# The step-size projection of a state-space mixer as one 32-column product, with its functions and some parameter loads moved

## What was changed

The 16 weight columns of the step sizes are split by GpSimd into a high and a low half, side by side, 32 columns, and are held while the high and the low activations (512 columns) pass. VectorE adds the two halves of the result, and a second, small product with `part_of` (ones that add rows h and h + 16) sums the parts and turns the result by tokens. This second product stands behind XBC4. Exp moves behind the opening of XBC4's convolution and Ln behind that of XBC5, with the silus of XBC3 to XBC5 behind Ln; the last VectorE part (`dt_finish`) stands ahead of XBC5's taps. In the first layer the row parameters and constants are loaded behind the seventh and eighth weight groups and not behind the fifth and sixth.

```diff
--- before.py
+++ after.py
@@ -169,8 +169,8 @@
         rstd = sb("rstd", [P, TT])
         rstd_all = sb("rstd_all", [P, S])
         yrstd = sb("y_rstd", [P, TT])
-        sm = sb("small", [P, 408])
-        eps = sm[:, 407:408]
+        sm = sb("small", [P, 424])
+        eps = sm[:, 423:424]
 
         PJ = ctx.enter_context(nc.psum_tensor("psum", [P, 8, 512], f32))
         PS = PJ[:, 0:5, :]
@@ -213,6 +213,9 @@
         bmx, bnm, bsm, brr = [small(2) for _ in range(4)]
         ssq = small(2 * TT)
         head_of, low_row = small(8), small(1)
+        part_of = small(16)
+        dtw_r = both[:, A_XG[0] + 4, :, :].rearrange("p h t -> p (h t)")[:, 0:256].rearrange("p (k n) -> p k n", k=KD)
+        dt_parts, dt_summed = pB[0:32, 1, :], quarter(3)[0:32, 768:1024]
         y_right = lambda tt: tmp[:, tt * 512:(tt + 1) * 512]
         squared = lambda c, tt: h32[:, 4 * c + 2 * tt:4 * c + 2 * tt + 2, :].rearrange("p k t -> p (k t)")
         half = lambda c: slice(c * 512, (c + 1) * 512)
@@ -462,12 +465,19 @@
 
             def scan_params(i):
 
-
-                if i:
-                    sp.wait_ge(step("mg_ready"), i * PAIRS)
-                    sp.sem_inc(loads_cleared, 1)
+                sp.wait_ge(step("mg_ready"), i * PAIRS)
+                sp.sem_inc(loads_cleared, 1)
+                step_weights_in(i)
+                row_params(i)
+
+            def step_weights_in(i):
+
                 lay = bass.ds(i, 1)
                 sp.dma_start(dtw[:, :, :], C["w_in"][lay, :, 3584:3600].rearrange("a (k p) n -> p (a k) n", p=P)).then_inc(step("dtw_in"), 16)
+
+            def row_params(i):
+
+                lay = bass.ds(i, 1)
                 sp.dma_start(rows1[:, :], C["rows_1"][lay, :].to_broadcast([P, NR1])).then_inc(step("rows_in"), 16)
 
             def mixer_params(i):
@@ -514,13 +524,15 @@
                         load(1, i, n, weight_source(1, i, g))
                     if i == 0:
                         if n == 4:
-                            scan_params(0)
-                            for dst, name in ((tri, "c_tri"), (amask, "c_amask")):
-                                sp.dma_start(dst[:, :], C[name]).then_inc(const_in, 16)
+                            step_weights_in(0)
+                        elif n == 6:
+                            row_params(0)
+                            sp.dma_start(tri[:, :], C["c_tri"]).then_inc(const_in, 16)
+                        elif n == 7:
+                            sp.dma_start(amask[:, :], C["c_amask"]).then_inc(const_in, 16)
                             sp.dma_start(rope[:, :, :, :].rearrange("p a b c -> p (a b c)"), C["c_rope"]).then_inc(const_in, 16)
-                        elif n == 5:
                             mixer_params(0)
-                        elif n == 6:
+                        elif n == 8:
                             bias_store()
                     if i + 1 < LAYERS and g["name"] == "UP4":
                         scan_params(i + 1)
@@ -553,12 +565,21 @@
 
         @block.gpsimd
         def _(pool):
+            def step_weights(pool, i):
+
+                pool.wait_ge(step("dtw_in"), i * 16 + 16)
+                pool.wait_ge(group_done, count(1, i, 2))
+                nc.gpsimd.tensor_copy(dtw_r[:, :, 0:16], dtw[:, :, :])
+                pool.drain()
+                nc.gpsimd.tensor_tensor(dtw_r[:, :, 16:32], dtw[:, :, :], dtw_r[:, :, 0:16].bitcast(f32), ALU.subtract).then_inc(step("dtw_split"), 1)
+
             nc.gpsimd.memset(tmp[:, 0:P], 1.0 / D).then_inc(setup, 1)
             pool.wait_ge(setup, 1)
             nc.gpsimd.tensor_copy(ones_r[:, :], tmp[:, 0:P]).then_inc(setup, 1)
             nc.gpsimd.memset(eps, EPS).then_inc(setup, 1)
             nc.gpsimd.memset(bias_row[:, 0:P], 0.0).then_inc(setup, 1)
             for i in range(LAYERS):
+                step_weights(pool, i)
                 pool.wait_ge(step("run_split"), i + 1)
                 nc.gpsimd.tensor_tensor(run_rows.rearrange("p (h t) -> p h t", t=P), bc(run_part, [P, 8, P], 1),
                                         bc(head_of, [P, 8, P], 2), ALU.mult).then_inc(step("run_rows"), 1)
@@ -758,13 +779,18 @@
             def norm_spread(b, i, which):
                 spread("rstd_ready", layer(b, i) * 2 + (which + 1), rstd, "rstd_spread")
 
+            def dt_products(i):
+
+                pe.wait_ge(step("dtw_split"), i + 1)
+                for k in range(KD):
+                    last = mm(dt_parts, dtw_r[:, k, :], both[:, A_H + k, :, :], start=k == 0, stop=k == KD - 1)
+                last.then_inc(step("dt_banks"), 1)
+
             def dt_proj(i):
-                pe.wait_ge(step("dtw_in"), i * 16 + 16)
+                pe.wait_ge(step("dt_summed"), i + 1)
                 for c in range(TT):
-                    for k in range(KD):
-                        last = mm(pC[:, 256 + 16 * c:272 + 16 * c], h32[:, k, c * P:(c + 1) * P], dtw[:, k, :],
-                                  start=k == 0, stop=k == KD - 1)
-                last.then_inc(step("dt_proj"), 1)
+                    last = mm(pC[:, 256 + 16 * c:272 + 16 * c], dt_summed[:, c * P:(c + 1) * P], part_of[0:32, :], start=True, stop=True)
+                last.then_inc(step("dt_banks"), 1)
 
             def scan_open(i, c):
 
@@ -915,7 +941,7 @@
 
             for i in range(LAYERS):
                 after = dict(
-                    XBC3=lambda: dt_proj(i),
+                    XBC3=lambda: dt_products(i), XBC4=lambda: dt_proj(i),
                     QK1=lambda: scan_open(i, 0), QK2=lambda: scan_rows(i, 0, 0),
                     V0=lambda: (scan_state(i, 0), scan_out(i, 0, 0), scan_rows(i, 0, 1)),
                     Z0=lambda: (scan_state(i, 1), scan_out(i, 0, 1)), Z1=lambda: scan_open(i, 1), Z2=lambda: scan_rows(i, 1, 0),
@@ -1143,13 +1169,13 @@
 
                 def dt_exp():
                     act.wait_ge(step("rows_in"), i * 16 + 16)
-                    act.wait_ge(step("dt_abs"), i + 1)
-                    A(dte, dta, ACT.Exp, scale=-1.0).then_inc(step("dt_exp"), 1)
-                    A(aexp, row("alog"), ACT.Exp).then_inc(step("a_exp"), 1)
+                    act.wait_ge(step("dt_inputs"), i * 2 + 1)
+                    A(dte, dta, ACT.Exp, scale=-1.0).then_inc(step("dt_functions"), 1)
+                    A(aexp, row("alog"), ACT.Exp).then_inc(step("dt_functions"), 1)
 
                 def dt_ln():
-                    act.wait_ge(step("dt_one"), i + 1)
-                    A(dtl, dtu, ACT.Ln).then_inc(step("dt_ln"), 1)
+                    act.wait_ge(step("dt_inputs"), i * 2 + 2)
+                    A(dtl, dtu, ACT.Ln).then_inc(step("dt_functions"), 1)
 
                 def xbc_silu(n):
                     act.wait_ge(step("xbc_conv"), i * 6 + n + 1)
@@ -1218,8 +1244,8 @@
 
                 early = dict(GA2=qk_copy, BB1=yc_high)
                 after = dict(
-                    XBC1=lambda: xbc_silu(0), XBC2=lambda: xbc_silu(1), XBC3=lambda: (xbc_silu(2), dt_exp()),
-                    XBC4=lambda: (xbc_silu(3), dt_ln()), XBC5=lambda: (xbc_silu(4), xbc_silu(5)),
+                    XBC1=lambda: xbc_silu(0), XBC2=lambda: xbc_silu(1), XBC3=lambda: xbc_silu(2),
+                    XBC4=dt_exp, XBC5=lambda: (dt_ln(), xbc_silu(3), xbc_silu(4), xbc_silu(5)),
                     QK2=lambda: (lam_exp(), rows_exp(0, 0)), V0=lambda: rows_exp(0, 1),
                     Z2=lambda: rows_exp(1, 0), GV0=lambda: rows_exp(1, 1), GV1=gm_square, GU0=qk_square,
                     GU1=lambda: small_root(i, "qk_sums", qs, 64, "qk_root"),
@@ -1618,23 +1644,33 @@
                     V.tensor_reduce(low_row, dtu[:, 0:16].rearrange("p (j r) -> p r j", r=4)[:, 1, :], AX.X, ALU.add)
                     ordered()
 
+                def dt_sum():
+
+                    if i == 0:
+                        dve.wait_ge(ident_in, 16)
+                        V.tensor_reduce(part_of, ident.rearrange("p (j h) -> p h j", h=16), AX.X, ALU.add)
+                    dve.wait_ge(step("dt_banks"), i * 2 + 1)
+                    V.tensor_copy(dt_summed, dt_parts[:, 0:S])
+                    ordered()
+                    TTo(dt_summed, dt_parts[:, S:2 * S], dt_summed, ALU.add).then_inc(step("dt_summed"), 1)
+
                 def dt_abs():
                     if i == 0:
                         head_marks()
-                    dve.wait_ge(step("dt_proj"), i + 1)
+                    dve.wait_ge(step("dt_banks"), i * 2 + 2)
                     dve.wait_ge(step("rows_in"), i * 16 + 16)
                     TTo(dtx.rearrange("p (c h) -> p c h", c=TT), pC[:, 256:288].rearrange("p (c h) -> p c h", c=TT),
                         bc(row("dtb"), [P, TT, 16], 1), ALU.add)
                     ordered()
-                    STT(dta, dtx, -1.0, dtx, ALU.mult, ALU.max).then_inc(step("dt_abs"), 1)
+                    STT(dta, dtx, -1.0, dtx, ALU.mult, ALU.max).then_inc(step("dt_inputs"), 1)
 
                 def dt_one():
-                    dve.wait_ge(step("dt_exp"), i + 1)
```

(11 more changed lines are left out.)

## What the kernel has to compute

```python
h = rmsnorm(x, attn_norm_g[layer])
proj = h @ w_in[layer]
gm_u, gm_v, ssm_z, ssm_xbc, ssm_dt, da_q, da_k, da_v, gates = split_cols(proj, IN_SIZES)
...
def mamba2_mixer(z, xbc, dt_raw, conv_w, conv_b, dt_bias, a_log, d_skip, norm_g):
    bsz, s = z.shape[:2]
    xbc = jax.nn.silu(causal_dwconv(xbc, conv_w, conv_b))
    xs, bm, cm = split_cols(xbc, (SSM_INNER, SSM_GROUPS * SSM_STATE, SSM_GROUPS * SSM_STATE))
    dt = jax.nn.softplus(dt_raw.astype(jnp.float32) + dt_bias.astype(jnp.float32))
    y = ssd_scan(xs.reshape(bsz, s, SSM_HEADS, SSM_HEAD_DIM), dt, a_log,
                 bm.reshape(bsz, s, SSM_GROUPS, SSM_STATE),
                 cm.reshape(bsz, s, SSM_GROUPS, SSM_STATE), d_skip)
    return rmsnorm(y * jax.nn.silu(z), norm_g)
```

## Baseline

| | before |
|---|---|
| median of three runs | 1842.04 us |
| profiled execution | 1842.17 us, span 1840.4 us |
| TensorE busy | 1826.8 us (99%) |
| TensorE weight loads busy | 1608.5 us (87%) |
| VectorE busy | 1334.7 us (73%) |
| ScalarE busy | 1026.5 us (56%) |
| GpSimd busy | 4.7 us |
| chain that ended last | TensorE 96%, VectorE 2%, ScalarE 1%, VectorE's queue 1% |
| HBM read | 327.33 MB, 178 GB/s over the span |

### Its profile

One profiled execution on the slowest core, in us unless ns is written; L12 is line 12 of the kernel. 1 busy time (PEld: TensorE's weight loads), 2 busy tenths in 40 slices (PEclk: granted clock), 3 DMA queues, 4 the chain that ended last, 5 costly groups with the idle time before them and its releaser, 6 DMA issues.

```text
span 1840.4 us, 26763 instructions
## 1 busy us (share of the span) xinstructions
PE 1826.8 (99%) x10766; PEld 1608.5 (87%) x10766; DVE 1334.7 (73%) x1893; ACT 1026.5 (56%) x1218; POOL 4.7 (0%) x10
## 2 busy tenths in 40 slices
PE   8999999999999999999999999999999999999998
PEld 8888889998888888899988888898888888889887
DVE  6868887986686887798656555679956555578974
ACT  5657645655465674465545456465544456556543
POOL 0000000000000000000000000000000000000000
PEclk9999999999999999999999999999999999999999
DMA  9876656555887765555565566465555556555553
GB/s 212 192 159 156 178 171 199 192 183 187 162 170 157 171 165 180 188 183 184 182 196 179 170 193 204 161 203 186 183 186 189 166 185 204 172 167 187 192 179 103
DMA packets 253315, 330.15 MB, mean 179 GB/s; under 512 B 25796, under 2 KB 165328, under 8 KB 253192
## 3 DMA queue, kind: packets, MB, share of 16 engines
q1 hardware_dynamic: 252928, 328.10, 61.1%
q10 hardware_dynamic: 264, 0.35, 0.1%
HBM read 327.33 MB, written 1.09 MB: 178 GB/s over the span
## 4 chain that ended last, share of the span: by engine, by line
PE 96%; DVE 2%; ACT 1%; DVEq 1%; DMA 0%; issue 0%; SPq 0%; ACTq 0%
PE psum L597 20%; PE psum L609 16%; PE psum L611 16%; PE psum L610 16%; PE psum L673 12%; PE psum L675 5%; PE psum L700 4%; PE psum L672 1%; PE psum L732 1%; DVEq L1445 1%; DMA w_raw<-in_w_in 0%; PE psum L816 0%; PE psum L943 0%; PE psum L980 0%; PE psum L960 0%; PE psum L967 0%
## 5 line engine op out<-in xcount | busy, mean ns | idle before, releaser
L416 ACT ACTIVATE w_hi<-w_raw 128x2048 fp32r<-128x2048 f32 (+2 forms) x310 | 575.8, 1858 | 289.4 <-PE psum L611 269.7
L408 DVE TENSOR_TENSOR w_low<-w_raw,w_hi 128x1024 fp32r<-128x1024 f32 (+1 forms) x310 | 372.8, 1203 | 261.0 <-ACT w_hi L416 252.7
L609 PE MATMUL psum<-w_hi,act 128*128 128x512 f32 x1280 | 505.3, 395 | 0.0
L611 PE MATMUL psum<-w_hi,act 128*128 128x512 f32 x1280 | 498.9, 390 | 0.0
L610 PE MATMUL psum<-w_low,act 128*128 128x512 f32 x1280 | 498.4, 389 | 0.0
L597 PE MATMUL psum<-act,w_hi 128*128 128x256 f32 x2112 | 384.6, 285 | 0.0
L409 DVE TENSOR_TENSOR w_low<-w_raw,w_hi 128x1024 fp32r<-128x1024 f32 (+2 forms) x310 | 363.0, 1171 | 0.0
L597 PEld LDWEIGHTS psum<-act,w_hi 128*128 128x128 f32 x2112 | 330.5, 192 | 2.0 <-issue 1.4
L673 PE MATMUL psum<-act,w_hi 128*128 128x512 f32 x960 | 330.5, 398 | 0.0
L597 PE MATMUL psum<-act,w_low 128*128 128x256 f32 x1056 | 299.4, 284 | 0.0
L611 PEld LDWEIGHTS psum<-w_hi,act 128*128 128x128 f32 x1280 | 240.3, 188 | 50.7
(11 more groups left out here) (260 smaller groups left out, 1493.0 us busy)
## 6 DMA issues: line engine op xcount, KB each, us to landing
w_raw<-in_w_in SPq DMA_DIRECT2D x123, 1024.0 KB, 5.9
w_raw<-in_ffn_w_up SPq DMA_DIRECT2D x40, 1024.0 KB, 5.1
w_raw<-in_w_up SPq DMA_DIRECT2D x40, 1024.0 KB, 5.1
w_raw<-in_ffn_w_down SPq DMA_DIRECT2D x16, 1024.0 KB, 5.0
w_raw<-in_w_down SPq DMA_DIRECT2D x16, 1024.0 KB, 4.9
w_raw<-in_w_branch_b SPq DMA_DIRECT2D x8, 1024.0 KB, 5.0
w_raw<-in_w_out SPq DMA_DIRECT2D x8, 1024.0 KB, 4.9
w_raw<-in_w_a SPq DMA_DIRECT2D x8, 1024.0 KB, 5.2
```

Of the source, the lines that this page charges most:

```text
L408: dve.tensor_tensor(lo[:, 0:cut, :], of[:, 0:cut, :], hi[:, 0:cut, :], ALU.subtract).then_inc(w_lo_front, 1)
L416: act.activation(group_view(whi, q % HIGH, g), group_view(raw, q % LOW, g), ACT.Copy).then_inc(w_hi, 1)
L609: mm(o, xh, hi[:, k, :], start=g["opens"] and k == 0, stop=False)
L611: last = mm(o, xl, hi[:, k, :], start=False, stop=g["closes"] > 0 and k == g["kt"] - 1)
```

## Measured

The edit hardly moved the run time (-0.29%).

The changed kernel takes 1838.63 us in the median of 13 executions (1837.93 to 1839.26); the kernel before, run beside it, 1843.75 us in the median of 13 (1841.62 to 1846.03). The ratio is 0.9971, 95% interval 0.9964 to 0.9978: faster by 0.29% (0.22% to 0.36%), about 5 us between the medians. The two profiled executions lie closer, 1842.17 and 1838.47 us, and their spans differ by 1840.4 - 1836.7 = 3.7 us. That the medians differ by more than the two traces is half of what had to be found out.

What follows compares the result with a forecast made beforehand. TensorE, 99% busy, was taken to bound the kernel unless other engines limit it. Savings of 0 to 0.3 plus 0.3 us with the logarithm's load, 1.1 to 2.5 us without, weighted about 1.3 us, gave 1840.7 us, range 1838.3 to 1842.8.

Steps and rivals of the forecast that it cites:

- likeliest case: Whole kernel: time within 0.2% of the kernel before, chance 0.86; faster by over 0.2% had 0.10, slower 0.04.
- most favourable case of the sum: Both layers: if Exp's table also holds the logarithm, no load is needed and 2.5 us in all is saved.
- TensorE's gain would be about 1.1 us a layer: Projection in each layer: eight wide matmuls 1.95 us plus recombining product 0.43 us replace 3.48 us; 2.2 us in all.
- the scan's opening is where TensorE and the vector chain meet: Scan's opening: TensorE already waited 0.3 us for the last silu, so the ScalarE and VectorE chain limits its gains.
- the logarithm and its 1.28 us table load would now stand between VectorE's split and the end of the step sizes: Vector chain, each layer: load and function, 1.5 us formerly beside the split, become exposed; net gain 0.2 us or so.
- Exp's table might hold the logarithm too: ScalarE, each layer: the logarithm's table load would go, net gain 1.4 us a layer, more than TensorE can use.
- may save that 1.36 us too: The 96 matmuls after the projection took 13.09 us against 11.73; a busier projection may save the difference.
- the stop at the scan's opening might make the clock fall in the new kernel: Each layer: TensorE idles 1 to 2 us, clock falls, 1.4 us each time; vector chain 1 us longer: 1846 us.
- the moved loads count nothing: First layer: parameter loads leave a stretch where no TensorE wait names them, so no time was counted.

## Looking back

### Why the prediction was right and where it was wrong

The forecast time was 1840.7 us with a range of 1838.3 to 1842.8; 1838.63 us lies inside, near its lower end. Its likeliest case, no change beyond 0.2%, did not come: the kernel is 0.29% faster, which had been given a chance of 0.10. That the number lies in the range is in part luck. The most favourable case of the sum was 2.5 us less, and 3.6 us came at full clock. The forecast also set out from 1842.04 us, three executions that all fell among the short ones; against that number the gain would be 3.4 us or 0.19%, and the other 1.7 us come of executions of the kernel before that the forecast did not know.

The main cause of the measured gain is the two parts of the change together, and it has three terms. They meet at the scan's opening, the point behind group QK1 where TensorE needs the step sizes and all six silus. First, Exp, Ln and three silus moved behind the openings of the convolutions take 2.46 us of waits out of VectorE's way in each layer and one of four table loads out of ScalarE's, so that the scan's opening can come earlier. With these moved and the old projection kept, the kernel took 1839.9 us at full clock against 1842.2 of before, 2.3 us less; with them put back and the new projection kept, it took 1844.95 us, no faster than before. Second, given that room, TensorE's shorter projection (1.85 + 0.54 us for 3.48 us in a layer) is worth 1.3 us more, 1839.9 to 1838.6 (0.9 us against the old projection in two runs, 1839.5 us). Third, the clock: with the projection as one run of 32 short matmuls 38 of 72 executions had a mean granted clock of 0.995 or less, with the wide product none of 33. In the kernel before it was 28 of 52, and these took 1844.9 and 1844.4 us in the medians of its two sets, against 1842.2 and 1842.1 us at full clock. With 2.4 us in 28 of 52 executions that is 1.3 us in the mean, an estimate. The first two make 3.6 us, close to the 3.7 us between the traces; all three make 4.9 us, which is the distance of the means of the 13 and 13 executions of the result (1843.48 and 1838.61 us). That low clock and long time go together is shown; in which stretch such executions lose the time is not, since none of them has a trace.

Point by point:

- That TensorE's gain would be about 1.1 us a layer: right. The projection was put at 1.95 + 0.43 = 2.38 us and the trace has 1.85 + 0.54 = 2.39 us.
- That the scan's opening is where TensorE and the vector chain meet, and that the change takes 1.63 + 0.83 us of VectorE's waits away there and adds 0.8 us for the sum: right, the copy and the sum of the 32 rows took 0.41 us each.
- That the logarithm and its 1.28 us table load would now stand between VectorE's split and the end of the step sizes, so that only 0.2 us a layer was left: wrong, and this is the step that failed. They run beside XBC5's taps, since the last VectorE part stands behind those taps; in the second layer the load starts at 529.01 us, the logarithm ends at 530.5 us, and VectorE asks for it at 532.97 us. The order of the places in the code had been misread. A term was missing as well: the three silus in a row need one table load less, 1.28 us of ScalarE, and the last silu, on which TensorE waited before, now ends at 533.5 us, ahead of the step sizes (534.6 us). With the 1.5 us given back the chain was short enough for TensorE to use nearly all of its own gain: the scan's opening came 3.48 us earlier in the second layer (535.35 for 538.83 us), 1.56 us in the first.
- That Exp's table might hold the logarithm too, which would have had the same effect: it did not happen, a load stands ahead of each (57.91 and 62.27 us in the first layer). The Trainium skill, page "ScalarE: Activation LUTs", section "Table sets: the hidden batching unit", says that one set holds both functions and that one load then serves both. This trace has two loads, so the set that was loaded for Exp here is not that one. The same page of the Trainium skill, section "What ACT_TABLE_LOAD costs", gives about 1283 ns for the load, and the trace agrees with 1.28 us. It adds a drain of about 1380 ns, 2.66 us in all, which this trace does not bear out: from the end of the split at 528.99 us to the start of the logarithm at 530.31 us are 1.32 us.
- That a busier projection "may save that 1.36 us too": it was named and not added to the sum. In the old order it was worth 0.4 us at most (without the fall, by splitting the old projection in halves, the span was 1840.0 against 1840.4 us), since the vector chain ended hardly earlier. Once that chain is short TensorE's own time counts: from the first layer's projection to the scan's opening the changed kernel with the old projection and no fall took 26.06 us (42.78 to 68.84), the kernel before 27.54 us (42.35 to 69.89). With 1.36 us the sum's 2.5 us become 3.9, near the 3.7 us between the traces. That reading is argued and not tried, as no trace has a fall in the new order. Beyond this the prediction took the clock of one execution for that of all: the three executions of the changed kernel with the old projection that had a clock of 0.994 took 4 us more than those at 0.997 or above.
- That the stop at the scan's opening might make the clock fall in the new kernel: it did not. TensorE stands 0.3 us there in the first layer, and the granted clock is 1.00 in all stretches from 20 to 72 us.
- That the moved loads count nothing: right, 1838.91 us with the old order of loads.

### What to carry to other kernels

An engine that is 99% busy still takes its end from a second chain if both meet at one point: shorten the second chain first, or the work taken off the first becomes waiting, as the 4.5 us for low halves did with the functions at their old places. A cheap matmul with few columns is not free: an unbroken run of such matmuls can be followed by a stretch at half clock, and here breaking the run up kept the clock as well as widening it did (none of 22 and none of 33 executions at 0.995 or less, against 38 of 72). And look at the mean clock of every execution before explaining a median; two groups of times at two clocks are two different facts, and one traced execution shows only one of them.

### What the chip showed that was not expected

The granted clock falls although TensorE never stands still. In the kernel before it went from 1.00 to 0.50 at about 47 us, after 32 matmuls of 16 columns from 42.35 to 45.83 us, with TensorE busy in every stretch, and came back at about 50 us. The same kernel with the new order of loads shows the same fall, with 0.50 from 46 to 48 us. In the first of these executions the same 32 matmuls at 512 us were followed by no fall, and in the changed kernel with the old projection those at 42.78 us neither. So it does not follow each time. Over all executions a mean clock of 0.995 or less came in 38 of 72 with one run of 32, in none of 22 with two runs of 16, and in none of 33 with the wide product. These are not counts of the fall seen at 47 us, as both executions that show it have a mean of 0.997. The Trainium skill, page "TensorE: Matmul & The Clock Gate", Part 1, says that a hardware block sets the array's clock by how busy the array has been, with a half and a full rate. The trace agrees in the two levels, 0.50 and 1.00, and the fall came here with no idle time before it.

A table load of ScalarE does not always wait with its function: the logarithm's load started at 62.27 us in the changed kernel's first layer, while the VectorE result that the logarithm waits for was made from 63.14 us on. Exp's load, whose function has a second wait ahead of it, stood until 57.91 us, just behind its VectorE input, which began at 57.63 us and took 0.19 us. Why the two differ was not tried.
